# Queries, keys, gates and branch outputs computed feature by token instead of token by feature

## What was changed

The queries, keys, gates and the branch products are computed by `piece_t`: the weights stand in the array, in four blocks of 128 columns, and the 256 tokens move. A piece has 12 matmuls of 256 columns instead of 6 of 512. The two value tiles keep `piece` and become the first and the last tile, which reorders the tiles. A token's root is now needed along the free axis, so it is spread over the partitions by one matmul (`diag`, `rsB`), and the finished tiles are read by VectorE alone (`take_turned`, `take_gate`), where before the two engines shared a tile and ScalarE read the gates. The rotary swap of halves is made by DMA on the GpSimd queue from tile to `swapped`, and the rotation then takes three steps for each of queries and keys instead of six. The transposes of queries, keys and merged rows go, and so do the copies behind them. Two copies in each head (`attnT`, `oT`) move from VectorE to ScalarE. The loop over tiles is written out.

```diff
-R_QSB, R_QDA, R_KSB, R_VSB, R_KDA, R_VDA = range(6)
+R_VSB, R_QSB, R_KSB, R_QDA, R_KDA, R_VDA = range(6)
...
+    rsB = cst[:, C_COS:C_COS + T]
+    diag = at(B_X + 4864, T).rearrange("p (m d) -> p m d", m=TB)
     squares = at(B_X, SLOT).rearrange("p (m d) -> p m d", m=TB)
     gsub = at(B_X + TEMPS - P, P)
     lamv = at(B_X + SLOT, 256).rearrange("p (v d) -> p v d", v=4)
-    rope_u, rope_v = (temp(1024).rearrange("p (b s f) -> p b s f", b=H, s=4) for _ in range(2))
+    swapped = [temp(2048) for _ in range(2)]
+    trig = at(B_X + SLOT + 256, 2 * T)
...
+        for n, r in enumerate((R_QDA, R_KDA)):
+            pool.wait_ge(s_fd, 2 + r + 1)
+            if n == 0:
+                pool.wait_ge(s_ssq, 2)
+            src = proj[:, r, :, :, :].rearrange("p h m d -> p (h m d)")
+            for k in range(4):
+                a, b = k * 32, (k ^ 1) * 32
+                pool.dma_start(swapped[n][a:a + 32, :], src[b:b + 32, :]).then_inc(s_sw2[n], 16)
         pool.wait_ge(s_roped, 2)
...
+        def piece_t(i, c, kc, banks, start, stop, between=None):
+            pe.wait_ge(s_wl, i * PT + (c + 1))
+            b = c % AHEAD
+            for nb in range(4):
+                o = ps[:, banks[nb // 2], nb % 2 * T:nb % 2 * T + T]
+                cols = slice(nb * P, (nb + 1) * P)
+                pe.matmul(o, wH[b][:, cols], xH[:, kc, :], start=start and nb % 2 == 0, stop=False,
+                          skip_group_check=True)
+                pe.matmul(o, wH[b][:, cols], xL[:, kc, :], start=False, stop=False, skip_group_check=True)
+                mm = pe.matmul(o, wL[b][:, cols], xH[:, kc, :], start=False, stop=stop, skip_group_check=True)
             mm.then_inc(s_pu, 1)
...
-        def a_tile(t, par):
+        def a_tile(t):
             for c in range(PT):
-                bank = 4 * par + c % 2
-                piece(t, c, c // 2, (bank, bank + 2), c < 2, c >= PT - 2)
-        a_tile(1, 1)
-        with pe.Fori(1, TILES_A // 2) as i:
-            for par in range(2):
-                pe.wait_ge(s_fd, 2 * i + (par + 1))
-                pe.wait_ge(s_fa, 2 * i + (par + 1))
-                a_tile(2 * i + par, par)
-        def turn_sb(h):
-            pe.wait_ge(s_hsb, 2 * h + 2)
+                if t == 1 and c == 16:
+                    pe.wait_ge(s_dg, 1)
+                    pe.wait_ge(s_cst, 32)
+                    pe.wait_ge(s_fd, 2 + 1)
+                    pe.wait_ge(s_fa, 2 + 1)
+                    pe.matmul(ps[:, 0, 0:T], ones, diag.rearrange("p m d -> p (m d)"), start=True,
+                              stop=True).then_inc(s_rb, 1)
+                bank = 4 * (t % 2) + 2 * (c % 2)
+                piece_t(t, c, c // 2, (bank, bank + 1), c < 2, c >= PT - 2)
+        a_tile(1)
+        pe.wait_ge(s_rbc, 1)
+        for t in range(2, TILES_A - 1):
+            pe.wait_ge(s_fd, t + 1)
+            a_tile(t)
+        pe.wait_ge(s_fd, TILES_A)
+        for c in range(PT):
+            piece(TILES_A - 1, c, c // 2, (4 + c % 2, 6 + c % 2), c < 2, c >= PT - 2)
...
+            gate_piece(2)
+            pe.wait_ge(s_hsb, h + 1)
...
-            for w in range(2):
-                for m in range(TB):
-                    mm = pe.transpose(ps[:, 4, (2 * w + m) * P:(2 * w + m + 1) * P], qk_sb[:, w, m, :], ident)
-            mm.then_inc(s_tsb, 1)
-        def turn_da(h):
-            pe.wait_ge(s_hda, 2 * h + 2)
-            pe.wait_ge(s_oS, h + 1)
-            for w in range(2):
-                for m in range(TB):
-                    mm = pe.transpose(ps[:, 7, (2 * w + m) * P:(2 * w + m + 1) * P], qk_da[:, w, m, :], ident)
-            mm.then_inc(s_tda, 1)
-        def head(i, par, last=False):
-            h = 2 * i + par
-            def gate_piece(p, par=par, i=i):
-                piece(i + TILES_A, 16 * par + p, p % 16, (2 * (par % 2), 2 * (par % 2) + 1),
-                      p == 0, p == KC - 1)
-            gate_piece(2)
-            pe.wait_ge(s_kd, h + 1)
-            pe.matmul(ps[:, 4, 0:256], qkT_sb[:, 1, 0:P], qkT_sb[:, 0, :], start=True, stop=True)
+            pe.matmul(ps[:, 4, 0:256], k_sb[:, 0:P],
+                      proj[:, R_QSB, bass.ds(h, 1), :, :].rearrange("p h m d -> p (h m d)"), start=True, stop=True)
             pe.matmul(ps[:, 4, 0:128], ident16[:], mask16[:, 0, :], start=False, stop=True,
                       skip_group_check=True)
-            pe.matmul(ps[:, 4, 256:384], qkT_sb[:, 1, P:T], qkT_sb[:, 0, P:T], start=True, stop=True,
+            pe.matmul(ps[:, 4, 256:384], k_sb[:, P:T],
+                      proj[:, R_QSB, bass.ds(h, 1), 1, :].rearrange("p h d -> p (h d)"), start=True, stop=True,
                       skip_group_check=True)
             pe.matmul(ps[:, 4, 256:384], ident16[:], mask16[:, 0, :], start=False, stop=True,
                       skip_group_check=True).then_inc(s_z, 1)
             gate_piece(3)
-            pe.wait_ge(s_ka, h + 1)
...
+                pe.matmul(ps[:, 5 + mp, 0:128], q_da[r, 0:P], k_da[r, 0:P], start=True, stop=True)
             for mp, r in enumerate(halves):
-                pe.matmul(ps[:, 5 + mp, 128:384], qkT_da[r, 0, P:T], qkT_da[r, 1, :], start=False, stop=True,
+                pe.matmul(ps[:, 5 + mp, 128:384], q_da[r, P:T], k_da[r, :], start=False, stop=True,
...
             if not last:
-                turn_sb(h + 1)
                 pe.wait_ge(s_ge, h + 2)
                 gate_piece(0, (par + 1) % 2, i + (par + 1) // 2)
-                turn_da(h + 1)
                 gate_piece(1, (par + 1) % 2, i + (par + 1) // 2)
                 turn_o(h)
...
-                    pe.wait_ge(s_Bt, 1)
-                bank = 4 * (c // 16) + c % 2
-                piece(10 + t, c, c // 2, (bank, bank + 2), c % 16 < 2, c % 16 >= 14)
-                if t == 1 and c == 20:
-                    pe.wait_ge(s_At, 2)
-                if t == 1 and 20 <= c < 28 and c % 2 == 0:
-                    turn_rows(merged, (c - 20) // 2, (c - 20) // 2)
+                    pe.wait_ge(s_Bt, 2)
+                bank = 4 * (c // 16) + 2 * (c % 2)
+                piece_t(10 + t, c, c // 2, (bank, bank + 1), c % 16 < 2, c % 16 >= 14)
...
-                if t == 0 and c in (8, 10, 12, 14):
-                    j = 4 + (c - 8) // 2
-                    if j == 4:
-                        pe.wait_ge(s_Bt, 2)
-                    turn_rows(merged, j, j)
...
+        dve.wait_ge(s_id, 16)
+        for m in range(TB):
+            ins = dve.tensor_scalar(diag[:, m, :], ident, rs[:, m:m + 1], None, ALU.mult)
+        ins.then_inc(s_dg, 1)
+        def take_turned(t):
+            dve.wait_ge(s_pu, t * PT + (PT + AHEAD))
+            dve.tensor_tensor(proj[:, bass.ds(t, 1), :, :, :].rearrange("p r h m d -> p (r h) (m d)"),
+                              ps[:, bass.ds((t % 2) * 4, 4), :].rearrange("p b (j t) -> p (b j) t", j=2),
+                              rsB.unsqueeze(1).to_broadcast([P, H, T]), ALU.mult).then_inc(s_fd, 1)
...
+        def rope_steps(n, r):
+            a = proj[:, r, :, :, :].rearrange("p h m d -> p h (m d)")
+            u = swapped[n].rearrange("p (h t) -> p h t", h=H)
+            cosB, sinB = (trig[:, k * T:(k + 1) * T].unsqueeze(1).to_broadcast([P, H, T]) for k in range(2))
+            return [(u, u, sinB, ALU.mult), (a, a, cosB, ALU.mult), (a, a, u, ALU.add)]
...
-            dve.wait_ge(s_tsb, h + 2)
-            link(dve.tensor_scalar(qkT_sb[:, 0, :], ps[:, 4, 0:256], float(P) ** -0.5, None, ALU.mult))
-            dve.tensor_copy(qkT_sb[:, 1, :], ps[:, 4, 256:512]).then_inc(s_kd, 1)
...
-                if p == 15:
-                    dve.wait_ge(s_att, h + 1)
-                    dve.tensor_copy(attnT, ps[:, 7, 0:384]).then_inc(s_atT, 1)
-                if p == 16:
-                    dve.wait_ge(s_osb, h + 2)
-                    dve.tensor_copy(oT[:, bass.ds(h, 1), :].rearrange("p h t -> p (h t)"),
-                                    ps[:, 4, 0:256]).then_inc(s_ost, 1)
...
+        def take_gate(i, par):
+            h = 2 * i + par
+            dve.wait_ge(s_pu, h * KC + (G_B + KC + AHEAD))
+            dve.tensor_tensor(gates[:, :, bass.ds(h, 1), :, :].rearrange("p r h m d -> p (r h) (m d)"),
+                              ps[:, 2 * par:2 * par + 2, :].rearrange("p b (j t) -> p (b j) t", j=2),
+                              rsB.unsqueeze(1).to_broadcast([P, 4, T]), ALU.mult).then_inc(s_ge, 1)
...
                 head(i, par)
+                take_gate(i, par)
                 norm_o(2 * i + par)
...
+        def gated(out, br, t, q):
+            src = ps[:, 4 * br + 2 * q:4 * br + 2 * q + 2, :].rearrange("p b (j t) -> p (b j) t", j=2)
+            g = gates[:, :, 4 * br + 2 * t + q, :, :].rearrange("p r m d -> p r (m d)")
+            return dve.tensor_tensor(out, src, g, ALU.mult)
...
-            act.wait_ge(s_tda, h + 2)
-            link(act.activation(qkT_da[:, 0, :], ps[:, 7, 0:256], ACT.Copy, scale=float(HD) ** -0.5))
-            act.copy(qkT_da[:, 1, :], ps[:, 7, 256:512]).then_inc(s_ka, 1)
...
```

(173 more changed lines are left out.)

26 lines of the change are left out of this document (9 added, 17 removed).

## The computation

```python
def reference(x, ...):
    h = rmsnorm(x, mix_norm_g)
    proj = h @ w_in                    # 2048 x 10240
    # q_sb, k_sb, v_sb, q_da, k_da, v_da: 1024 columns each; g_sb, g_da: 2048 each
    q_sb, k_sb, v_sb, q_da, k_da, v_da, g_sb, g_da = jnp.split(proj, split_at, axis=-1)
    q1, q2, k1, k2 = rope(q_da[..., :64]), rope(q_da[..., 64:]), rope(k_da[..., :64]), rope(k_da[..., 64:])
    o_sb = stick_breaking(q_sb, k_sb, v_sb)                 # 8 heads of 128
    o_da = rmsnorm(diff_attn(q1, q2, k1, k2, v_da, lam), diff_subnorm_g) * (1 - lam_init)
    merged = sigmoid(g_sb) * (o_sb @ w_branch_sb) + sigmoid(g_da) * (o_da @ w_branch_diff)
    x = x + merged @ w_out
    x = x + hierarchical_moe(rmsnorm(x, ffn_norm_g), ...)   # 32 experts, top 2 inside the top group
    return rmsnorm(x, final_norm_g)
```

## Baseline

| | |
|---|---|
| time, median of 3 runs | 1613.77 us (1612.65 to 1613.92) |
| the profiled execution's own time | 1614.09 us |
| its span | 1612.3 us |
| TensorE busy, 0 to 700 us | 49 to 50 us of nearly every 50 us |
| TensorE busy, 750 to 850 us | 36.87 and 20.80 us of 50 us |
| DMA, from 700 us on | 420 to 431 GB/s, share 1.00 or more |
| L564, transposes of x and of the merged rows | 64, 9.8 us in all |
| L638 and L646, transposes of queries and keys | 32 and 32, 4.8 us each in all |
| one head, 304.5 to 332.5 us | PE 27.90, DVE 19.73, ACT 16.57 us busy of 28.0 |

### Its profile

How to read it: one execution, slowest core, us unless ns; L and a number is a source line. 1 busy time by engine, 2 the same in 40 slices (tenths; PEclk the granted TensorE clock), 3 DMA queues, 4 the chain that set the end, 5 groups by cost and what they waited for, 6 DMA issues and landing times.

```text
span 1612.3 us, 18573 instructions
## 1 busy us (share of the span) xinstructions
PE 1277.6 (79%) x7050; PEld 815.9 (51%) x7050; DVE 541.0 (34%) x1026; ACT 417.2 (26%) x799; POOL 37.3 (2%) x62
## 2 busy tenths in 40 slices
PE   9999999999999999999647647648657648558446
PEld 7888888877887888855114114114114115114111
DVE  5655568766767666430200200200200201101003
ACT  5544445656566555411000000000000000000001
POOL 2000001010000000000000000000000000000001
PEclk9999999999999999999878878879869878879877
DMA  9645545444434656799999999999999999999996
GB/s 337 252 174 202 208 166 199 157 156 156 147 136 150 246 187 226 301 414 430 431 432 429 430 432 432 430 432 432 430 432 432 430 431 430 431 431 432 430 429 264
DMA packets 77628, 529.14 MB, mean 328 GB/s; under 512 B 4656, under 2 KB 5376, under 8 KB 53904
## 3 DMA queue, kind: packets, MB, share of 16 engines
q1 hardware_dynamic: 76816, 524.88, 79.6%
q0 software_dynamic: 768, 3.65, 0.6%
HBM read 526.42 MB, written 2.10 MB: 328 GB/s over the span
## 4 chain that ended last, share of the span: by engine, by line
PE 58%; DMA 37%; DVE 2%; SPq 1%; issue 1%; ACT 1%; DVEq 0%; ACTq 0%
DMA arena<-in_w_up 21%; PE ps L574 13%; DMA arena<-in_w_down 12%; PE ps L576 12%; PE ps L575 12%; PE ps L933 9%; PE ps L973 5%; DMA arena<-in_w_gate 3%; SPq L479 1%; PE ps L868 1%; PE ps L880 1%; PE ps L564 0%; PE ps L842 0%; DVE split L1049 0%; PE ps L784 0%
## 5 line engine op out<-in xcount | busy, mean ns | idle before, releaser
L933 PE MATMUL ps<-arena,late 128*32 128x512 f32 x1776 | 274.1, 700 | 155.8 <-DMA arena<-in_w_up 155.3
L1049 DVE TENSOR_TENSOR split<-arena,split 128x512 fp32r<-128x512 f32 x448 | 307.1, 694 | 228.8 <-ACT split L1560 226.6
L574 PE MATMUL ps<-split 128*128 128x512 f32 x896 | 358.3, 400 | 2.9 <-ACT arena L1653 1.9
L576 PE MATMUL ps<-split 128*128 128x512 f32 x896 | 350.4, 391 | 0.0
L575 PE MATMUL ps<-split 128*128 128x512 f32 x896 | 349.9, 390 | 0.0
L1560 ACT CAST split<-arena 128x512 fp32r<-128x512 f32 x448 | 274.4, 622 | 270.8 <-PE ps L576 265.5
L933 PE MATMUL ps<-late 128*32 128x512 f32 x264 | 131.0, 669 | 92.3 <-DMA arena<-in_w_gate 92.3
L933 PEld LDWEIGHTS ps<-arena,late 128*32 128x32 f32 x1776 | 70.0, 126 | 263.3 <-issue 173.4
L574 PEld LDWEIGHTS ps<-split 128*128 128x128 f32 x896 | 168.8, 188 | 37.3 <-ACT arena L1653 2.4
L576 PEld LDWEIGHTS ps<-split 128*128 128x128 f32 x896 | 168.7, 188 | 36.6
L575 PEld LDWEIGHTS ps<-split 128*128 128x128 f32 x896 | 168.9, 188 | 32.1
(11 more groups left out here) (261 smaller groups left out, 628.1 us busy)
## 6 DMA issues: line engine op xcount, KB each, us to landing
arena<-in_w_up SPq DMA_DIRECT2D x61, 2048.0 KB, 19.8
arena<-in_w_down SPq DMA_DIRECT2D x52, 2048.0 KB, 23.3
arena<-in_w_gate SPq DMA_DIRECT2D x48, 2048.0 KB, 21.3
arena<-in_w_in SPq DMA_DIRECT2D x39, 2048.0 KB, 7.5
late<-in_w_gate SPq DMA_DIRECT2D x15, 2048.0 KB, 14.2
arena<-in_w_out SPq DMA_DIRECT2D x8, 2048.0 KB, 7.7
late<-in_w_down SPq DMA_DIRECT2D x8, 2048.0 KB, 15.1
arena<-in_w_branch_sb SPq DMA_DIRECT2D x4, 2048.0 KB, 7.8
```

Source lines behind the costliest of these rows:

```text
L574: pe.matmul(o, xH[:, kc, cols], wH[b], start=start, stop=False)
L576: mm = pe.matmul(o, xH[:, kc, cols], wL[b], start=False, stop=stop)
L933: mm = pe.matmul(ps[SLOTS * e:SLOTS * e + SLOTS, up, :], xgT[:, kc, SLOTS * e:SLOTS * e + SLOTS], expert_words(it, i, e, c), start=(kc == ...
L1049: dve.tensor_tensor(wL[b], piece_of_ring(c), wH[b].bitcast(F32), ALU.subtract).then_inc(s_wl, 1)
```

## Forecast, written ahead of the run

TensorE was taken to bound the kernel up to about 690 us, the expert weights streaming behind it. Terms 2 - 4.9 - 1.1 + 8.5 + 0.4 = +5 us gave 1619 us, range 1602 to 1645 us.

## Timing with the edit

New time over old: 1.0141, so slower.

The changed kernel takes 1635.3 us (median; 1635.24 to 1639.22), the kernel before 1613.8 us. The ratio is 1.0141, 95% interval 1.0127 to 1.0154: slower by 21.5 us. The profiled execution has a span of 1633.4 us, against 1612.3 us. The lines of its page that matter are the engine totals and the costliest groups of the dense part.

The account below looks back on a forecast made before the run.

Parts of the forecast that it names:

- The cost of the turned pieces: TensorE's 320 turned pieces: twelve loads of a piece take 1.37 us, about the same as before; +2 us in all.
- a risk for +38 us: Load-bound turned pieces: 0.125 us instead of 0.115 us for each of 3,840 matmuls; the larger risk on the slower side.
- The gate read in VectorE's norm chain: End of each head: the gate read, moved from ScalarE, lengthens seven heads by 1.2 us each, +8.5 us.
- The head transposes: 64 transposes removed in the heads: taking them away only lengthens TensorE's 0.54 us wait for VectorE's norm chain.
- The merged transposes: 32 transposes of merged rows, in TensorE's path: removal saves half of L564's 9.8 us, -4.9 us.
- the first head: Transposes removed in the first head: it alone gives about 1.1 us.
- the spreading matmul: The matmul that spreads the roots over the partitions: adds 0.4 us.
- The strongest other way: Heads: gate read finds VectorE free earlier and hides; removed transposes give 7 us there, 5 us behind; 1602 us; faster 0.27.

## Review

### Why the direction was right and the size was not

The main cause of the loss is the form of the pieces. Products that were 6 matmuls of 512 moving columns became 12 of 256, each with its own load of 128 weight columns. In the kernel before with nothing changed but this cut, the time was 1634.2 us against 1614.5 us, +20 us where the whole change made +21.5 us. A 512-column matmul started every 227 ns; a 256-column matmul with its load starts every 120 ns, so a piece takes 1.440 instead of 1.362 us, 320 times. The rest of the change nearly cancels out: at the last dense matmul the gate read in VectorE's chain costs 8 us, and everything else, the removed transposes above all, gives back 6.

The forecast of a slower kernel rested on the gate read, +8.5 us of a sum of +5 us. The direction would have come out the same without it: with the norm put ahead of the gate read the kernel is still 15 us slower than the kernel before.

**The cost of the turned pieces (forecast: +2 us in all).** This is the step that failed. The prediction took the distance between loads around a few short matmuls, 0.12 us or slightly less, put it at 0.114 to 0.115 us, and set it beside half of a 512-column matmul, also 0.114 us. The two loads that it showed stand 0.12 us apart (318.33 and 318.45 us), and twelve times that is 1.44 us a piece and not 1.37 us: the price that was measured. It named 0.125 us as a risk for +38 us, and the truth lay between: 0.120 us against 0.1135 us, 6.5 ns more for each of 3,840 matmuls, 25 us, of which 20 us reached the end. Two things were wrong in the reading. Two decimals of a timeline can't price an event that happens 3,840 times, where 5 ns are 19 us. And two costs of equal length were taken to hide fully behind each other. Stretches of 32 matmuls in one kernel show that they don't: the load alone needs 111 ns, the 256-column matmul with a small load 113 ns, the pair 120 ns. The Trainium skill's page "TensorE: Matmul & The Clock Gate", section "Back-to-back issue gap", says that in a stream of load and matmul pairs the spacing is set by both operations; the 120 ns of the pair agree. The Trainium skill has on the same page, section "LDWEIGHTS (loading the stationary operand)", the load's time in ns as its columns divided by 1.2, which gives an estimate of 107 ns for 128 columns. The 111 ns measured here are near it.

**The gate read in VectorE's norm chain (forecast: +1.2 us a head, +8.5 us).** The mechanism was right and the size nearly so. Before `turn_o`, the transposes of a head's output, TensorE waits for rest subtraction, root and scaling on VectorE, and the gate read of 1.22 us stands in that row. With the norm put first, a head's period fell by 1.14 us, from 29.34 to 28.20 us, and the branch products began 7.9 us sooner. The time fell by 6 us, to 1629.4 us, as 1.3 us were lost again to a granted clock of 0.50 behind the wait ahead of the branch products. The terms don't add up as the prediction added them, though. A head took 1.32 us more than before, close to the forecast, but for more than one reason. Slower pieces alone lengthened the period by only 0.62 us, since they first fill the wait that was there. The gate read added 0.7 us on top: its 1.14 us, less 0.44 us that the removed transposes and copies give where it is out of the chain.

**The head transposes (forecast: their removal is worth nothing in the heads).** Borne out for the kernel as it was changed: put back into it as unread transposes, they took 6 us out of the 11.1 us of waiting and left the period at 29.34 us. It doesn't hold by itself. With cut pieces in the old layout TensorE no longer waited for the norm chain, and the transposes stood in its path: that kernel's period is 28.64 us, and the one without transposes and with the norm put first has 28.20 us. The 0.44 us a head showed only with the gate read out of the chain.

**The merged transposes (forecast: -4.9 us), the first head (-1.1 us), the spreading matmul (+0.4 us).** From the last turn_o to the last dense matmul the changed kernel takes 179.5 us and the old layout with cut pieces 183.2 us, 3.7 us in favour of the change. That is what the 32 merged transposes were worth. The forecast took half of the 9.8 us for which 64 transposes kept TensorE busy, 0.153 us each; in the trace of the kernel before they start every 0.108 us, and the busy time holds their modelled ends. The first head gained nothing: up to the masks of its first scores the changed kernel is 0.75 us behind the kernel with cut pieces. Its own transposes are gone (0.65 us less between the first gate piece and the masks), but in the value tile ahead of it TensorE waited twice for a rest subtraction that came late on VectorE. The first stood behind the read of a finished turned tile (2,048 elements a partition, 2.28 us) and a few small operations, the second behind a rotary step of the same size (2.28 us):

```profile
247.20 0.19 PEld L578 LDWEIGHTS ps<-split 128*128 128x128 f32 x1 [0.78 <-DVE split L1051]
250.73 0.19 PEld L578 LDWEIGHTS ps<-split 128*128 128x128 f32 x1 [0.94 <-DVE split L1051]
```

The tile with the spreading matmul took 46.49 us and a turned tile without it 46.08 us, 0.4 us as forecast. The forecast had no term for the wait ahead of the branch products, which the last gate read ends; with that read on VectorE it grew from 1.9 to 3.2 us.

**The whole.** At the last dense matmul the change is 22.2 us late. The cut of the pieces makes +20.15 us and the gate read in the chain +7.9 us. Up to the branch products all the rest comes to -0.6 us: the removed head transposes against the added waits. Behind their start the merged transposes give -3.7 us, and -1.5 us comes from the granted clock, which fell to 0.50 for 3.4 us in the kernel with cut pieces and stayed at 1.00 in the changed one (its four pieces there took 5.86 us against 7.34 us). What let the clock stay up in one trace and not in the others was not tried. The terms are differences between neighbouring kernels, and in another order the same total would be shared out otherwise. The experts pass the shift on: 900 us of that stage moved at 426 GB/s with nearly the same counts before and after.

**The strongest other way (1602 us, VectorE free earlier, the gate read hidden).** The copies left VectorE idle time, but the read did not come earlier by it: in the head shown it began 0.6 us after the start of the rest subtraction, at its very end. That subtraction began at 314.74 us, right behind ScalarE's cast (314.09 us, 0.62 us long), which had waited 0.82 us for TensorE to have used its buffer. Copies taken off an engine don't make a chain shorter that waits for something else.

### What to carry to other kernels

Choose the side that stands in the array by the length of what moves: with 256 tokens, a layout that makes tokens the moving side doubles the loads, and where the load is about as long as the matmul the pair is slower than either (120 ns against 111 and 113 ns here). Count what transposes cost only where the engine isn't waiting anyway, and compare that with a few nanoseconds times the number of matmuls. Ask again once something else has changed: a wait that hid work can be gone. Take their price from the distance between starts and not from the busy time. Before an operation moves to another engine, look at which chain on that engine somebody is waiting for, and put it behind that chain.

### What was not expected of the hardware

- A matmul with rounded float32 operands took 227 ns for 512 moving columns, 113 ns for 256 and 59 ns for 128 when at most 64 columns were loaded for the shorter ones, at a granted clock of 1.00: nearly proportional, with no fixed cost worth counting.
- A load of 128 columns of that type paces short matmuls at 111 ns; with 64 or 32 columns a 128-column matmul started every 59 to 60 ns. Load and matmul of near-equal length don't hide each other: 111 and 113 ns give 120 ns.
- The granted clock fell from 1.00 to 0.50 for 3.4 us around the start of the branch products in the traces of the kernel before (after a wait of 1.9 us), of the one with cut pieces (1.9 us) and of the one with the norm put first (3.2 us), and not in that of the changed kernel, which had waited 3.2 us too. In these stretches 512 columns took 427 ns and 256 columns 213 ns, and two kernels of the same pieces lost 1.3 and 1.5 us by it.
- The record of such a load lasts 187 to 192 ns, longer than the 111 ns at which loads follow each other, so its duration can't be used as its price. The page of the profile shows loads busy for 908.3 us after and 815.9 us before, 92 us more, for a loss of 21.5 us.
